# A hybrid decoder trunk with its stage handovers done token tile by token tile

### What is the reference?

```python
for l in range(DEPTH):                              # DEPTH = 2, x is (1, 256, 1024)
    h = _rmsnorm(x, g_pre_mix[l])
    m = _hybrid_mixer(h, ...)                       # w_in, three groups of attention heads, w_o
    x = x + _rmsnorm(m, g_post_mix[l])
    h = _rmsnorm(x, g_pre_ffn[l])
    f = _swiglu(h, ...) if l % 2 == 0 else _moe(h, ...)   # 4096 wide; top 2 of 8 experts, 3584 wide
    x = x + _rmsnorm(f, g_post_ffn[l])

def _rmsnorm(x, g):
    return x * lax.rsqrt(jnp.mean(x * x, axis=-1, keepdims=True) + NORM_EPS) * g
```

### Which lines change?

At the ends of the output projections and of the dense feed-forward part, TensorE completes tile 0 over the last pieces and then tile 1; the post-norm and pre-norm of tile 0 run meanwhile, and the next stage begins with tile 0. In the post-norm the weights `g_post` are multiplied in before the root is there. Single matmuls whose results nobody reads (`keep_clock`) are put in at some of these places, 19 of them between routing and the experts. In attention, the score matmuls of the first 128 queries in jobs other than B take 256 key columns instead of 128 (the second half goes to unused columns), the `diag` matmul comes last instead of first, and the second value matmul has 128 columns instead of 64. At the end of the kernel each tile waits for its own two gathered rows instead of for all four.

```diff
+        def row_bank(b, t, half):
+            return (4 + 2 * t if b % 2 else 4 * t) + half
...
-                                    ).then_inc(y_back.sem, 16)
+                                    ).then_inc(y_back[t].sem, 16)
                     for t in range(NT):
                         to_rstd(t, 1, post_sq, post_sq.at(b, t + 1), post_rstd)
+                        if b < 3:
+                            to_rstd(t, 1, pre_sq, pre_sq.at(b + 1, t + 1), pre_rstd)
...
+            def turn_h(b, t):
+                pe.wait_ge(hn_ready.sem, hn_ready.at(b, t + 1))
+                for half in range(2):
+                    for k in range(4):
+                        last = pe.transpose(ps[:, row_bank(b, t, half), k * P:(k + 1) * P],
+                                            view(zone, HN + t * D + 4 * half + k, [[KD, P]]), ident)
+                    last.then_inc(hn_turned.sem, 1)
+            def keep_clock(count, bank):
+                for i in range(count):
+                    pe.matmul(ps[:, bank, 0:384], ident, con[:, 0:384], start=True, stop=True)
...
+                turn_h(2 * layer, 0)
...
+                else:
+                    pe.wait_ge(h_ready.sem, h_ready.at(2 * layer, 2))
+                    begin(LATENT_A)
+                    token_major(2, 0, LATENT_A, 0, 256, 0)
+                    keep_clock(1, 7)
+                    turn_h(2 * layer, 1)
+                    begin(LATENT_B)
+                    token_major(2, 256, LATENT_B, 0, 160 + N_GATES, 0)
+                    pe.wait_ge(h_ready.sem, h_ready.at(2 * layer, 4))
+                    for i, col, n in latents:
+                        end(token_major(3, col, i, 0, n, 1))
...
-                    pe.matmul(ps[:, j % 2, 0:SPAN], diag[:, halvings, :], spans[:, span, :], start=True, stop=False,
-                              skip_group_check=True)
-                    for dst, q0, n in ((ps[:, j % 2, 0:P], 0, P), (ps[:, j % 2, P:SPAN], P, S)):
+                    near = ps[:, j % 2, 0:P] if kind == "B" else view(ps, j % 2 * 512, [[SPAN, 2], [1, P]])
+                    for dst, q0, n in ((near, 0, P if kind == "B" else S), (ps[:, j % 2, P:SPAN], P, S)):
                         for i, (q, k) in enumerate(pairs):
-                            last = pe.matmul(dst, q[:, q0:q0 + P], k[:, 0:n], start=False, stop=(i == len(pairs) - 1),
-                                             skip_group_check=True)
+                            pe.matmul(dst, q[:, q0:q0 + P], k[:, 0:n] if n == P or q0 else k.rearrange("p (a n) -> p a n", a=2),
+                                      start=(q0 == 0 and i == 0), stop=False, skip_group_check=True)
+                    last = pe.matmul(ps[:, j % 2, 0:SPAN], diag[:, halvings, :], spans[:, span, :], start=False, stop=True,
+                                     skip_group_check=True)
...
-                            own = ps[:, bank + t, col:col + HEAD]
                             wide = view(ps, (bank + t) * 512 + col, [[256, 2], [1, HEAD]])
                             pe.matmul(wide, lhs[0], v, start=(i == 0), stop=False, skip_group_check=True)
-                            pe.matmul(own, lhs[0], v[:, 1, :], start=False, stop=False, skip_group_check=True)
+                            pe.matmul(view(ps, (bank + t) * 512 + col + 256, [[-256, 2], [1, HEAD]]), lhs[0], v,
+                                      start=False, stop=False, skip_group_check=True)
...
+                def product(i, kk, t):
+                    n, part, k = MIXER_AT[layer] + N_W_IN + i, i // 2, HALF_F * i + kk
+                    lhs = [m[part][:, k % 4, t * P:(t + 1) * P] for m in (mix_hi, mix_lo)]
+                    for half in range(2):
+                        last = passes(ps[:, 2 * t + half, :], lhs,
+                                      piece_view(n, kk * D + half * 512, [[1, 512]]), k == 0, k == KD - 1)
+                    return last
...
+                wait_piece(pe, lo_ready, MIXER_AT[layer] + N_W_IN, 0)
+                for kk in range(HALF_F):
+                    for t in range(NT):
+                        last = product(0, kk, t)
+                last.then_inc(piece_used.sem, 1)
+                turn_mixed(layer, 1)
+                for i in (1, 2, 3):
                     if i == 2:
...
+                        pe.wait_ge(mix_ready.sem, mix_ready.at(layer, 3))
+                    wait_piece(pe, lo_ready, MIXER_AT[layer] + N_W_IN + i, 0)
                     for kk in range(HALF_F):
...
+                        last = product(i, kk, 0)
+                last.then_inc(near_done.sem, 1)
+                pe.wait_ge(mix_ready.sem, mix_ready.at(layer, 4))
+                for i in (1, 2, 3):
+                    for kk in range(HALF_F):
+                        if (i, kk) == (3, 1):
+                            turn_h(2 * layer + 1, 0)
+                        last = product(i, kk, 1)
                     last.then_inc(piece_used.sem, 1)
...
+                def quarter(i, t):
+                    n, bank, half = DENSE_AT + i, i // 2 * 2 + t, i % 2
+                    wait_piece(pe, hi_ready, n, 0)
+                    for part in range(2):
+                        if part:
+                            wait_piece(pe, lo_ready, n, 0)
+                        for kk in range(HALF_K):
+                            k = HALF_K * half + kk
+                            lhs, rhs = tokens(k, t), piece_view(n, kk * FCH, [[1, FCH]])
+                            for a in lhs[0:2 - part]:
+                                last = pe.matmul(ps[:, bank, :], a, rhs[part], start=k == 0 and part == 0 and a is lhs[0],
+                                                 stop=k == KD - 1 and part == 1, skip_group_check=True)
+                    return last
+                pe.wait_ge(h_ready.sem, h_ready.at(1, 2))
+                for i in (0, 1, 2):
+                    quarter(i, 0)
+                turn_h(1, 1)
+                keep_clock(1, 5)
                 pe.wait_ge(h_ready.sem, h_ready.at(1, 4))
-                gate_up(DENSE_AT, 0, 1, tokens, NT, first=True)
+                for i in (0, 1, 2):
+                    quarter(i, 1).then_inc(piece_used.sem, 1)
+                for t in range(NT):
+                    last = quarter(3, t)
+                last.then_inc(piece_used.sem, 1)
                 turn(1, NT)
...
+                def down_half(i, t):
+                    n, half = DENSE_AT + 2 + i, i % 2
+                    wait_piece(pe, lo_ready, n, DCH - 1)
+                    for ff in range(HALF_F):
+                        f = HALF_F * half + ff
+                        lhs = act_hi[:, t, f * P:(f + 1) * P], act_lo[:, t, f * P:(f + 1) * P]
+                        for c2 in range(2):
+                            last = passes(ps[:, 4 + 2 * t + c2, :], lhs, piece_view(n, ff * D + c2 * 512, [[1, 512]]),
+                                          False, i == 3 and f == FCH // P - 1)
+                    return last
...
+                gate_up(DENSE_AT - 2, DCH - 1, DCH, tokens, NT)
+                pe.wait_ge(act_ready.sem, DCH - 1)
+                down_half(0, 0)
+                down_half(0, 1).then_inc(piece_used.sem, 1)
+                down_half(1, 0)
+                pe.wait_ge(prod_ready.sem, DCH)
+                turn_last(0).then_inc(near_turned.sem, 1)
+                down_half(1, 1).then_inc(piece_used.sem, 1)
+                turn_last(1).then_inc(act_turned.sem, 1)
+                pe.wait_ge(near_act.sem, 1)
+                down_half(2, 0)
+                down_half(3, 0).then_inc(near_done.sem, 1)
+                pe.wait_ge(act_ready.sem, DCH)
+                down_half(2, 1).then_inc(piece_used.sem, 1)
+                down_half(3, 1).then_inc(piece_used.sem, 1)
+                keep_clock(3, 3)
...
+                for t in range(NT):
+                    if t:
+                        keep_clock(6, 0)
+                        turn_h(3, 1)
+                    pe.wait_ge(h_ready.sem, h_ready.at(3, 2 * t + 2))
+                    cols = slice(t * P, (t + 1) * P)
+                    for k in range(KD):
+                        last = passes(ps[0:N_EXP, 4, cols], (router_hi[:, k, :], router_lo[:, k, :]),
+                                      (h_hi[:, k, cols], h_lo[:, k, cols]), k == 0, k == KD - 1)
...
                     route()
+                    keep_clock(19, 0)
...
+            def junction(b):
+                post_norm(b, 0)
+                pre_norm(b + 1, 0)
+                if b != 1:
+                    split_next(b, 0)
+                    split_rows(b + 1, 0)
+                    post_norm(b, 1)
+                    split_next(b, 1)
+                    pre_norm(b + 1, 1)
+                    split_next(b, 2)
+                    split_rows(b + 1, 1)
...
-                for i in range(3, 6):
-                    split(w_o_at + i, 0)
-                wait_piece(act, piece_used, w_o_at + 3, 0)
+                split(w_o_at + 3, 0)
```

(200 more changed lines are left out.)

33 lines of the change are left out of this document (22 added, 11 removed).

### What does the profiler show before the change?

The page is one execution under the profiler, slowest core; times in us unless marked ns, Lnnn a source line. Parts: engine busy times, 40 slices in busy tenths (PEclk is TensorE's granted clock), DMA queues, the critical chain, the costliest instruction groups (busy, mean ns, idle before and its releaser), DMA issues.

```text
span 1732.8 us, 20865 instructions
## 1 busy us (share of the span) xinstructions
PE 1609.6 (93%) x7928; PEld 1372.3 (79%) x7928; DVE 1228.2 (71%) x1060; ACT 1009.5 (58%) x978; POOL 46.0 (3%) x77
## 2 busy tenths in 40 slices
PE   6999789999969899569999999999999999999993
PEld 6889678888859898458888888888888888888882
DVE  4755444444456554548888888898888888888883
ACT  4444344334333452247777777777777777777771
POOL 0010000000010000100000000000000000000001
PEclk9995789999989965789999999999999999999996
DMA  9673255555544110179999999999999999999992
GB/s 304 218 241 122 85 194 187 184 186 194 177 135 143 49 50 1 61 263 382 371 374 395 370 380 393 373 381 385 369 394 382 362 395 371 381 392 371 383 344 86
DMA packets 208358, 469.10 MB, mean 271 GB/s; under 512 B 11440, under 2 KB 34672, under 8 KB 208112
## 3 DMA queue, kind: packets, MB, share of 16 engines
q1 hardware_dynamic: 204192, 446.56, 71.6%
q0 software_dynamic: 1536, 16.78, 2.8%
q10 hardware_dynamic: 2576, 5.05, 0.8%
HBM read 461.02 MB, written 19.92 MB: 278 GB/s over the span
## 4 chain that ended last, share of the span: by engine, by line
PE 90%; DVE 5%; ACT 2%; DMA 1%; issue 1%; POOL 1%; ACTq 0%; POOLq 0%; DVEq 0%
PE ps L993 30%; PE ps L1033 15%; PE ps L1000 15%; PE ps L1041 8%; PE ps L689 3%; PE ps L690 3%; PE ps L691 3%; PE ps L1019 2%; PE ps L932 2%; PE ps L897 2%; PE ps L930 1%; PE ps L910 1%; PE ps L931 1%; PE ps L781 1%; DVE w_lo L1491 1%
## 5 line engine op out<-in xcount | busy, mean ns | idle before, releaser
L1491 DVE TENSOR_TENSOR w_lo<-raw,w_hi 128x2048 fp32r<-128x2048 f32 x410 | 936.0, 2288 | 272.0 <-ACT w_hi L1167 271.1
L1167 ACT ACTIVATE w_hi<-raw 128x2048 fp32r<-128x2048 f32 x410 | 783.6, 1915 | 360.1 <-PE ps L1000 229.8
L993 PE MATMUL ps<-w_hi,hg_hi 128*128 128x512 f32 x896 | 355.3, 397 | 1.4 <-DVE hg_lo L1934 1.4
L993 PE MATMUL ps<-w_hi,hg_lo 128*128 128x512 f32 x896 | 350.3, 391 | 0.0
L1000 PE MATMUL ps<-w_lo,hg_hi 128*128 128x512 f32 x896 | 240.6, 390 | 0.0
L1000 PEld LDWEIGHTS ps<-w_lo,hg_hi 128*128 128x128 f32 x896 | 168.8, 188 | 35.8
L993 PEld LDWEIGHTS ps<-w_hi,hg_hi 128*128 128x128 f32 x896 | 169.0, 189 | 35.5 <-DVE hg_lo L1934 1.8
L993 PEld LDWEIGHTS ps<-w_hi,hg_lo 128*128 128x128 f32 x896 | 169.0, 189 | 33.8
L1033 PE MATMUL ps<-w_hi,act_hi 128*128 128x512 f32 x576 | 178.7, 392 | 4.2 <-DVE act_lo L1831 4.2
L1033 PE MATMUL ps<-w_hi,act_lo 128*128 128x512 f32 x576 | 178.1, 390 | 0.0
L1041 PE MATMUL ps<-w_lo,act_hi 128*128 128x512 f32 x576 | 152.3, 391 | 0.0
(11 more groups left out here) (265 smaller groups left out, 1865.1 us busy)
## 6 DMA issues: line engine op xcount, KB each, us to landing
raw<-in_moe_w_gate_dram SPq DMA_DIRECT2D x112, 1024.0 KB, 6.9
raw<-in_moe_w_up_dram SPq DMA_DIRECT2D x112, 1024.0 KB, 6.7
raw<-in_moe_w_down_dram SPq DMA_DIRECT2D x112, 1024.0 KB, 6.7
raw<-in_w_in_dram SPq DMA_DIRECT2D x16, 1024.0 KB, 7.2
raw<-in_ffn_w_gate_dram SPq DMA_DIRECT2D x16, 1024.0 KB, 5.0
raw<-in_ffn_w_up_dram SPq DMA_DIRECT2D x16, 1024.0 KB, 5.1
raw<-in_ffn_w_down_dram SPq DMA_DIRECT2D x16, 1024.0 KB, 5.0
raw<-in_w_o_dram SPq DMA_DIRECT2D x8, 1024.0 KB, 6.8
```

Of the source, the lines that this page charges most:

```text
L993: pe.matmul(ps[:, bank + t, :], lhs(k, t)[i], hi, start=k == 0 and i == 0, stop=False, skip_group_check=True)
L1167: act.activation(w_hi[:, n % SPLITS, 0:words], raw[:, n % RING, 0:words], ACT.Copy).then_inc(hi_ready.sem, 1)
L1491: dve.tensor_tensor(w_lo[:, n % SPLITS, 0:words], raw[:, n % RING, 0:words], w_hi[:, n % SPLITS, 0:words].bitcast(F32), ALU.subtract).then ...
```

### What were the times without the change?

| | us |
|---|---|
| time, median of 3 runs | 1733.32 (1717.6 to 1736.37) |
| the profiled execution: time | 1734.65 |
| its span | 1732.8 |
| TensorE busy in the span | 1609.6 (93%) |
| VectorE, ScalarE busy | 1228.2 (71%), 1009.5 (58%) |
| TensorE's share of the chain that ended last | 90% |

### What happened to the run time?

New time over old: 0.9615, so faster.

The changed kernel takes 1665.05 us (median of 10 runs, 1663.42 to 1665.97) against 1735.77 us before on the same chip (10 runs, 1713.85 to 1736.63): ratio 0.9615, 95% interval 0.9583 to 0.9648. The profiled execution after took 1663.97 us, with a span of 1662.2 us and a mean clock of 0.979.

The account below looks back on a forecast made before the run. TensorE was taken to set the end nearly everywhere. Savings of 33 us outside attention gave 1700 us with attention unchanged; with the clock kept in one attention layer, the forecast was 1688 us, range 1655 to 1719.

Parts of the forecast that it names:

- The price of the clock: Attention: some 60 us a layer run at half clock; at the full rate they would shrink to about 40.
- The likeliest case: Attention: the wider matmuls keep TensorE's clock up in one of the two layers, giving about 1688 us.
- a close call: Attention: an earlier run of 1717.6 us suggested that whether the clock falls is close, so the middle case was chosen.
- kept in both, about 1660: Attention: the wider matmuls keep TensorE's clock up in both layers, giving about 1660 us.
- The handovers: Between stages: tile 0 starting early at three places, warm clock after long gaps and shorter tail save 33 us together.
- The first handover: First output projection to dense part, dense matmuls starting 14.8 us after it: tile 0 finished ahead saves 11 us.
- The second: Dense part to second mixer, again 14.8 us: tile 0 finished ahead saves 11 us, its last transposition included.
- The third: Handover ahead of the router, which needs both tiles: only the chain part that served tile 0 goes, 5 us.
- the warmer start: After the two long handover gaps: a warm TensorE clock is worth 3 us.
- The tail: End of the kernel: the shorter tail saves 3 us.
- The strongest way to the other side: Clock falls in both layers, extra columns cost 16 us, idle matmuls overrun 10 us, splits between norms cost more: about 1735 us.

### Why was the prediction right in its direction and range, and where its steps missed?

The forecast was 1688 us, in a range of 1655 to 1719; measured were 1665. The main cause of the 70 us saved is TensorE's clock in attention. Before, it fell from 2.4 to 1.2 GHz some 23 us into each attention and stayed there for the rest of it, although TensorE was busy in all of each 8 us stretch from then on. After, it is 1.00 throughout, and each attention takes 55.6 us instead of 75.2. It takes only one edit: with the second value matmul widened from 64 to 128 columns and nothing else changed, the kernel took 1688.5 us against 1734.8, with both attentions at 1.00 and 55.5 us. The columns added are read by nobody. The order of the score matmuls is not the cause: with the `diag` matmul moved alone the time was 1735.6 us. Nor is it TensorE's waits by themselves: up to the point of the fall they are the same with the narrow and with the wide value matmul (0.21, 0.41, 0.61 and 0.96 us, within 0.01), and only with the narrow one does the clock go to 0.50 there. All edits outside attention, alone, took 1709.5 us: 25 us of the saving, with the clock falling as before.

Point by point:

- **The price of the clock was put somewhat too low.** The forecast was that about 60 us a layer at half clock would shrink to about 40, so 40 us in both layers; the attention edits alone gave 46 (1688.7 us against 1734.8). At half clock were some 65 us a layer (125.7 to 190.6 us in the first), 52 of them in attention and the rest in the start of the output projection. Attention gave 19.6 us a layer, the stretch to the second mixed transposition 2.9. The Trainium skill, page "TensorE: Matmul & The Clock Gate", section "Wait — 56ns, not 53.3ns?", puts back-to-back matmuls at N over 1.2 GHz cold and N over 2.4 GHz and 2.5 ns warm, so 427 and 216 ns for 512 columns. The chain of waits of the kernel before agrees nearly: those of its output projection follow each other every 0.43 us and, once the clock is back, every 0.23. The 52 us in attention lost less than half of themselves, in part because TensorE then waits for VectorE: 5.0 us in all, where before it was 2.2.
- **The likeliest case was the wrong one.** The step "clock kept in one layer, about 1688" was taken as likeliest on a close call. The profile shows it kept in both layers, all ten times lie within 3 us of each other, and "kept in both, about 1660" is what came: 1665. The changed kernel is less close to the fall than taken: the whole attention edit adds 448 columns to most jobs, and 192 are enough. That it came within 5 us of this case is in part luck, as attention gave 46 us where 40 were forecast and the rest 25 where it was 33. The Trainium skill, page "TensorE: Matmul & The Clock Gate", section "What's actually happening", calls the throttled state the default and says that activity releases it; by that rule more work for TensorE holds the clock, and the run with the widened value matmul agrees (1.00 against 0.50). How busy TensorE's rows are does not tell the two apart: the kernel before shows it busy 8.00 of each 8.00 us at a clock of 0.50.
- **The handovers were priced too high: 33 us forecast; all edits outside attention save 25 us alone (1709.5 against 1734.8), and 10 of these come from an edit that was not counted (next point).** The first handover was put at 11 us and its whole stretch shrank by 2.7: tile 0's pre-norm waits 6.5 us for its weights `g_in`, a load that stands in the queue behind a weight piece and the second layer's compression weights and was issued at 178.03 us only. With that load put ahead the same stretch shrank by 5.7 us more, and the kernel took 1661.6 us. What remains is the start of the dense part, where TensorE waits for `h_lo`, `w_lo` and the first activation, 4.8 us together. The second was put at 11 and its stretch gave 9.7. The third was put at 5 and gave 4.8, with the warmer start in it, for which 3 more had been counted. The tail was put at 3: from TensorE's last matmul to the end 27.1 us became 24.5.
- **One edit was not counted at all.** The split of the first mixed heads moved ahead of the last attention group's output on VectorE. With attention's matmuls as before, the stretch between the two transpositions of mixed heads went from 15.4 to 10.4 us a layer. A 3.4 us wait of TensorE for this split went with it, and fewer of the matmuls behind it ran at half clock (six instead of thirteen). It was not run by itself; the other edits of the output projection act in the same stretch, but the wait that ended there named this split.
- **The strongest way to the other side did not come.** It had the clock still falling in both attentions and the 19 idle matmuls ahead of the experts overrunning the gathering of their rows by 10 us. With these 19 left out the experts started no earlier (55.65 us after the second mixed transposition, against 55.45 with them) and at half clock: the overrun is some 0.2 us.
- **The two groups of times before** (1713 to 1718 and 1733 to 1739 us, mean clocks 0.948 and 0.930) had been taken as a sign that the fall is a close thing. The distance of 21 us, and the clock of 0.948 half way to the 0.966 with both attentions kept, fit one attention keeping its clock in the lower group; no profile of that group was taken, so it stays a reading.

What stays open: whether it is the number of columns as such or their evenness over the matmuls that holds the clock, and whether the narrow kernel would keep it if TensorE did not have to wait for VectorE. The idle matmuls other than the 19, and `g_post` multiplied in ahead of the root, were not run by themselves.

### What carries over to other kernels?

Where a profile shows TensorE busy all the time and its granted clock at half, look at what its matmuls move, not only at its waits: here, widening one small matmul over columns that nobody reads was worth 46 us. At full clock these columns cost nothing: the first 23.46 us of attention, up to where the clock had fallen, took the same time with and without them. When a handover is split by tile, follow every operand of the earlier tile, small norm weights too: a load that was early enough for both tiles can be late for the first. And read small moves in a long diff as changes of their own.

### What did the hardware show that was not expected?

TensorE stayed at half clock for some 50 us of attention while its rows show it busy 8.00 of each 8.00 us, and it did not come back there. It came back in the output projection: its 512-column matmuls begin at 184.56 us, behind a wait of 3.35 us, and those to 190.05 us are 0.43 us apart, those from 190.77 us 0.23. With the edits outside attention alone, where no wait stands ahead of them, they begin at 182.44 us, and only the first six are at the slow pace. And 192 unread columns more in each job decided between 75.2 and 55.5 us a layer, though up to the fall the two kernels go through the same jobs in the same time, with the same waits.
